# Twelve modulation pieces summed on VectorE instead of TensorE, and ScalarE's first work reordered, in a hybrid attention and mixture-of-experts layer

**Profiler page.** One profiled execution on the slowest core, in us unless ns is written; L12 is line 12 of the kernel. 1 busy time (PEld: TensorE's weight loads), 2 busy tenths in 40 slices (PEclk: granted clock), 3 DMA queues, 4 the chain that ended last, 5 costly groups with the idle time before them and its releaser, 6 DMA issues.

```text
span 930.1 us, 11727 instructions
## 1 busy us (share of the span) xinstructions
PE 877.5 (94%) x4406; PEld 513.7 (55%) x4406; DVE 420.8 (45%) x820; ACT 236.4 (25%) x377; POOL 90.5 (10%) x158
## 2 busy tenths in 40 slices
PE   2899999999999999999899999999999989898887
PEld 2666788988877665688444344434434433333333
DVE  2541555545476446643744434434433434333325
ACT  3442332346557453413100000000000000000340
POOL 2100211300000000412001011001001101010100
PEclk9999999999999999999999999999999999999999
DMA  9987765420342204643989999999999999999996
GB/s 312 352 266 243 255 232 187 187 86 13 114 114 86 91 0 181 254 199 110 367 343 418 421 421 421 420 421 421 422 422 422 422 420 422 421 422 422 421 415 262
DMA packets 67631, 275.05 MB, mean 296 GB/s; under 512 B 8757, under 2 KB 29757, under 8 KB 40453
## 3 DMA queue, kind: packets, MB, share of 16 engines
q1 hardware_dynamic: 62132, 264.67, 72.1%
q0 software_dynamic: 3952, 9.19, 2.6%
q10 hardware_dynamic: 1504, 0.61, 0.3%
HBM read 263.71 MB, written 14.70 MB: 299 GB/s over the span
## 4 chain that ended last, share of the span: by engine, by line
PE 77%; DMA 8%; SPq 8%; DVE 3%; ACT 3%; issue 1%; ACTq 0%; DVEq 0%
PE ps L728 27%; PE ps L1127 17%; PE ps L1146 9%; DMA arena<-in_w_expert_down 7%; SPq L458 6%; PE ps L1101 5%; DMA arena<-in_w_ada 2%; PE ps L935 2%; PE ps L675 1%; PE ps L927 1%; PE ps L1111 1%; PE ps L846 1%; PE ps L891 1%; PE ps L1136 1%; PE ps L881 1%
## 5 line engine op out<-in xcount | busy, mean ns | idle before, releaser
L1127 PE MATMUL ps<-arena,hT 128*64 128x512 f32 x1024 | 229.2, 596 | 5.3 <-DMA arena<-in_w_expert_up 4.6
L1127 PEld LDWEIGHTS ps<-arena,hT 128*64 128x64 f32 x1024 | 69.7, 137 | 147.2 <-issue 132.9
L1146 PE MATMUL ps<-arena,hT 128*64 128x512 f32 x512 | 116.9, 598 | 12.4 <-DMA arena<-in_w_expert_down 12.3
L2066 DVE TENSOR_SCALAR hT<-hT 128x256 f32<-128x256 f32 x32 | 9.4, 293 | 238.6 <-ACT hT L1517 238.6
L728 PE MATMUL ps<-slot_r,xs_r 128*128 128x512 f32 x320 | 106.2, 404 | 0.7 <-issue 0.7
L728 PE MATMUL ps<-xs_r,slot_r 128*128 128x512 f32 x320 | 101.4, 398 | 2.9 <-DVE hT_r L1631 1.7
L728 PE MATMUL ps<-slot_r,hT_r 128*128 128x512 f32 x224 | 88.1, 393 | 0.0
L728 PEld LDWEIGHTS ps<-slot_r,xs_r 128*128 128x128 f32 x320 | 77.3, 262 | 10.9 <-issue 2.6
L1146 PEld LDWEIGHTS ps<-arena,hT 128*64 128x64 f32 x512 | 34.1, 136 | 74.1 <-issue 58.5
L1513 ACT ACTIVATE hT<-ps,slot_rstd 128x512 f32<-128x512 f32 x32 | 22.0, 687 | 200.9 <-PE ps L1101 200.9
L728 PEld LDWEIGHTS ps<-xs_r,slot_r 128*128 128x128 f32 x320 | 58.1, 188 | 18.2 <-issue 3.4
(11 more groups left out here) (304 smaller groups left out, 1028.4 us busy)
## 6 DMA issues: line engine op xcount, KB each, us to landing
arena<-in_w_expert_gate SPq DMA_DIRECT2D x64, 1024.0 KB, 24.7
arena<-in_w_expert_up SPq DMA_DIRECT2D x64, 1024.0 KB, 26.8
arena<-in_w_expert_down SPq DMA_DIRECT2D x32, 2048.0 KB, 29.5
xn<-in_w_ada SPq DMA_DIRECT2D x16, 1024.0 KB, 4.9
arena<-in_w_in SPq DMA_DIRECT2D x12, 1024.0 KB, 8.4
arena<-in_w_ada SPq DMA_DIRECT2D x8, 1024.0 KB, 12.0
arena<-in_w_branch_gate SPq DMA_DIRECT2D x4, 2048.0 KB, 8.4
xs<-in_x SPq DMA_DIRECT2D x8, 512.0 KB, 7.9
```

The lines of the kernel that those rows point to most:

```text
L1127: mm = pe.matmul(ps[64 * h:64 * h + 64, 2, :], xeT[:, xb, k, CAP * j:CAP * (j + 1)], w_gu(b)[:, :, k, 256 * h:256 * h + 256], start=(k == ...
L1146: mm = pe.matmul(ps[64 * h:64 * h + 64, 4, :], hhT[:, f % 2, 64 * (f // 2):64 * (f // 2) + 64], w_dn(b)[:, f, h * CH:(h + 1) * CH], start= ...
```

**Timings so far.**

| what | value |
|---|---|
| time, median of 3 runs | 933.72 us (933.02 to 936.42) |
| the profiled execution's own time | 931.92 us |
| its span | 930.1 us |
| TensorE matmul busy | 877.5 us (94%) |
| VectorE busy | 420.8 us (45%) |
| ScalarE busy | 236.4 us (25%) |
| granted TensorE clock | 0.999 |
| TensorE busy, 20-us windows from 40, 60, 80, 100, 120, 140 us | 17.63, 19.77, 20.00, 20.00, 20.00, 20.00 us |
| VectorE busy, the same windows | 10.32, 5.04, 5.58, 12.57, 9.57, 11.44 us |
| loads of a modulation piece (1024 KB), issue to landing, median | 4.9 us |
| DMA from 500 to 700 us | 421 GB/s |

**Reference program.**

```python
c_act = silu(c)
mod = c_act @ w_ada + b_ada
shift1, scale1, gate1, shift2, scale2, gate2 = split(mod, 6)
h = rms_norm(x, g_norm_mix) * (1 + scale1) + shift1
proj = h @ w_in                                # 3072 columns: q, k, v of two attentions
# dilated attention (q/k norm, partial rotary: cos, sin of the positions) and stick-breaking attention
g_dil, g_sb = split(sigmoid(h @ w_branch_gate), 2)
merged = g_dil * (o_dil @ w_branch_dil) + g_sb * (o_sb @ w_branch_sb)
x = x + gate1 * (merged @ w_out)
h2 = rms_norm(x, g_norm_ffn) * (1 + scale2) + shift2
x = x + gate2 * moe(h2)                        # 32 experts, 2 per token
```

**Patch.** Pieces 0 to 11 are no longer multiplied on TensorE: VectorE multiplies each by its column of `c` and adds it to a running sum in SBUF, behind the units that `ADA_AFTER` names. A product with ones sums each round's result over the partitions (`ada_total`); pieces 12 to 15 stay on TensorE, behind units 18, 20, 21 and 22. The first nine pieces come through two slots. ScalarE makes the second half of the first high split before its sixth chunk of `h`, and the sine behind the evictions of units 0 to 2. SyncE issues the second bias load. The zeros that clear a buffer in HBM are read from the space of the last gate, once all units are done.

```diff
+        zeros = gT[:, 2 * KC - 1, :]
...
-        zeros = xnf[:, 2048 - CH:2048]
...
+        ada_slots = [ada_slot, arena[:, base + 1024:base + 3072]]
+        ada_sum = [arena[:, base + 4096:base + 6144], arena[:, base + 8192:base + 10240]]
+        TWO_SLOTS, ON_DVE = 9, 12
...
+            def load_ada(n):
+                if n == 1:
+                    sp.wait_ge(ada_used, KC)
+                if n >= 2:
+                    sp.wait_ge(ada_acc, min(n - 1 if n < TWO_SLOTS else n, ON_DVE))
+                if n > ON_DVE:
+                    sp.wait_ge(ada_used, KC + 2 + n - ON_DVE)
...
+            load_cols(1)
+            load_ada(0)
+            load_ada(1)
+            sp.wait_ge(first_T, 5)
+            load_bias(sp, 1)
+            load_cols(2)
+            for n in range(2, 6):
+                load_ada(n)
+            load_cols(3)
+            for n in range(6, 9):
+                load_ada(n)
+            load_cols(4)
+            load_ada(9)
+            load_cols(5)
+            load_ada(10)
...
-            pool.wait_ge(ada_used, 3 * KC)
+            columns(1)
+            pool.wait_ge(ada_used, KC + 2 + 2 * KC - ON_DVE)
+            pool.wait_ge(proj_done, NU)
             link(pool.memset(zeros, 0.0))
...
+            def ada_total(r):
+                pe.wait_ge(mod_rows, 4 + r)
+                pe.wait_ge(ada_acc, KC if r == 0 else ON_DVE)
                 for j in range(4):
+                    mm = pe.matmul(ps[32 * j:32 * j + 32, 7, :], one[:, 0:32], ada_sum[r][:, j * CH:(j + 1) * CH],
+                                   start=True, stop=(r == 0), tile_position=(0, 32 * j))
+                mm.then_inc(ada_used, 1)
+
+            ON_PE = {2 * KC + 2: 12, 2 * KC + 4: 13, 2 * KC + 5: 14, 2 * KC + 6: 15}
...
-            ada_more(0)
...
-                if u <= 2 * KC:
-                    ada_more(u - 1)
+                if u == KC + 2:
+                    ada_total(0)
+                if u == 2 * KC + 2:
+                    ada_total(1)
+                if u in ON_PE:
+                    ada_piece(ON_PE[u])
...
             for cc in range(KC):
+                if cc == KC - 2:
+                    split_hi(0, 1)
...
-            split_hi(0, 1)
-
-            act.wait_ge(trig_arg, 1)
-            act.activation(cos16[:, :, 0:HALF], cos_arg, ACT.Sin).then_inc(trig_ok, 1)
-            act.activation(sin16[:, :, HALF:ROPE_DIM], sin_arg, ACT.Sin).then_inc(trig_ok, 1)
-            exp_and_ln()
-            act.wait_ge(first_T, 5)
-            load_bias(act, 1)
...
             for u in range(NU):
                 ch, t = divmod(u, NT)
+                if u == 3:
+                    act.wait_ge(r_arg, 1)
+                    act.activation(cos16[:, :, 0:HALF], cos_arg, ACT.Sin).then_inc(trig_ok, 1)
+                    act.activation(sin16[:, :, HALF:ROPE_DIM], sin_arg, ACT.Sin).then_inc(trig_ok, 1)
+                    exp_and_ln()
...
+            ADA_AFTER = {2: (0, 1, 2, 3), 5: (4,), 6: (5, 6), 8: (7,), 11: (8,), 12: (9,), 15: (10,), 16: (11,)}
+
+            def ada_piece(n):
+                r, k = divmod(n, KC)
+                dve.wait_ge(ada2_in[ada_place(n)], ada_load(n))
+                w, total, c_k = ada_slots[ada_place(n)], ada_sum[r], crep[:, k, 0:1]
+                if k == 0:
+                    ins = dve.tensor_scalar(total, w, c_k, None, ALU.mult)
+                else:
+                    ins = dve.scalar_tensor_tensor(out=total, in0=w, scalar=c_k, in1=total, op0=ALU.mult, op1=ALU.add)
+                ins.then_inc(ada_acc, 1)
...
-                if u in (KC, 2 * KC):
-                    mod_round(u // KC)
+                if u in (KC + 3, 2 * KC + 7):
+                    mod_round(1 if u < 2 * KC else 2)
...
                 if t in (1, 2):
                     split_lo(ch + 1, t - 1)
+                for i in ADA_AFTER.get(u, ()):
+                    ada_piece(i)
```

More of the change, by code:

```diff
@@ L183, in hybrid_layer, with ada_place, ada_load @@
         gate1b = arena[:, 5 * SLOT_W + 2 * KC * P:5 * SLOT_W + 2 * KC * P + D]
+        ada_slots = [ada_slot, arena[:, base + 1024:base + 3072]]
+        ada_sum = [arena[:, base + 4096:base + 6144], arena[:, base + 8192:base + 10240]]
+        TWO_SLOTS, ON_DVE = 9, 12
+        def ada_place(n):
+            return n % 2 if n < TWO_SLOTS else 0
+        def ada_load(n):
+            return 16 * sum(ada_place(i) == ada_place(n) for i in range(n + 1))
         def ada_first(j):
@@ L260, in hybrid_layer @@
         ada_in = [sem(f"ada_in{k}") for k in range(8)]
-        ada2_in = sem("ada2_in")
+        ada2_in = [sem(f"ada2_in{i}") for i in range(2)]
+        ada_acc = sem("ada_acc")
         w_ld = [sem(f"w_ld{j}") for j in range(10)]
@@ L276, in hybrid_layer @@
         cols_ok = sem("cols_ok")
-        trig_arg, trig_ok = sem("trig_arg"), sem("trig_ok")
+        trig_ok = sem("trig_ok")
         ss_ok, var_ok, seed_ok, xn_ok = sem("ss_ok"), sem("var_ok"), sem("seed_ok"), sem("xn_ok")
@@ L296, in hybrid_layer @@
         rstd_ok = sem("rstd_ok")
-        lo_last = sem("lo_last")
         x1t_ps, x1t_dve, x1t_act, lg_ps = sem("x1t_ps"), sem("x1t_dve"), sem("x1t_act"), sem("lg_ps")
@@ L415, in _, with load_cols @@
             sp.wait_ge(hT_ps, KC)
[L416 to L420, removed]
-                lo = 2048 * (1 + n // KC)
[L422 to L430, removed]
-                    sp.wait_ge(proj_done, NT * (ch - 2))
-                    load_half(ch, n % NT)
+            def load_ada(n):
[5 more added lines that the diff above has]
+                    sp.wait_ge(ada_used, KC + 2 + n - ON_DVE)
+                lo = 2048 * (1 + n // KC)
+                sp.dma_start(ada_slots[ada_place(n)], ada_rows[:, n % KC, lo:lo + 2048]
+                             ).then_inc(ada2_in[ada_place(n)], 16)
+            def load_cols(ch):
+                if ch >= 3:
+                    sp.wait_ge(proj_done, NT * (ch - 2))
+                for half in range(2):
+                    load_half(ch, half)
+            load_cols(1)
[13 more added lines that the diff above has]
+            load_ada(10)
+            sp.wait_ge(mod_out, 16)
+            sp.wait_ge(gates_kept, 1)
+            load_bias(sp, 2)
+            load_ada(11)
+            load_ada(12)
             for j in range(4):
+                if j == 1:
+                    for n in range(13, 2 * KC):
+                        load_ada(n)
                 if j < 2:
@@ L566, in _ @@
                 m, t, ch = u - QK_FIRST, u % NT, u // NT
-                if m == 1:
+                if m == 4:
                     columns(0)
-                if m == KC + 2:
-                    columns(1)
                 tt = t + (NT if ch != C_QK0 else 0)
@@ L670, in _ @@
             pe.wait_ge(consts, 6)
-            def ada(lhs_k, rhs, first, last):
+            def ada_total(r):
+                pe.wait_ge(mod_rows, 4 + r)
+                pe.wait_ge(ada_acc, KC if r == 0 else ON_DVE)
                 for j in range(4):
-                    mm = pe.matmul(ps[32 * j:32 * j + 32, 7, :], crep[:, lhs_k, :], rhs[:, j * CH:(j + 1) * CH],
-                                   start=first, stop=last, tile_position=(0, 32 * j))
+                    mm = pe.matmul(ps[32 * j:32 * j + 32, 7, :], one[:, 0:32], ada_sum[r][:, j * CH:(j + 1) * CH],
[3 more added lines that the diff above has]
+            def ada_piece(n):
+                pe.wait_ge(ada2_in[ada_place(n)], ada_load(n))
+                for j in range(4):
+                    mm = pe.matmul(ps[32 * j:32 * j + 32, 7, :], crep[:, n % KC, :],
+                                   ada_slots[ada_place(n)][:, j * CH:(j + 1) * CH],
+                                   start=False, stop=(n == 2 * KC - 1), tile_position=(0, 32 * j))
                 mm.then_inc(ada_used, 1)
@@ L729, in split_product @@
                 return mm
[L731 to L737, removed]
             pe.wait_ge(whi_ok, 1)
@@ L1098, in gather @@
                         else:
-                            pe.wait_ge(lo_last, 1)
+                            pe.wait_ge(rk_in, 3)
                     for part in (xs_r, xn_r):
@@ L1353, in store_qk @@
                     dst = QT if ch == C_QRES else KT
+                    if t == 0 and ch == C_QRES:
+                        act.wait_ge(ada_acc, TWO_SLOTS - 1)
+                    if t == 0 and ch == C_KRES:
+                        act.wait_ge(ada_used, KC + 1)
                     act.activation(dst[:, 2:6, t * P:(t + 1) * P], src, ACT.Copy).then_inc(qk_stored, 1)
@@ L1365, in _ @@
                 elif ch == C_VRES:
+                    if t == 0:
+                        act.wait_ge(ada_used, KC + 2)
                     act.activation(VR[:, t, :], bank, ACT.Copy).then_inc(proj_act, 1)
@@ L1379, in gate_exp_ @@
                 act.wait_ge(gate_ps, f + 1)
+                if f == 2 * KC - 1:
+                    act.wait_ge(zero_out, 16)
                 act.activation(gT[:, f, :], ps[:, gate_bank(f), :], ACT.Exp, scale=-1.0).then_inc(gate_exp, 1)
```

(25 more changed lines are left out.)

**After the run.** The edit saved 0.8% of the run time.

| | before | after |
|---|---|---|
| time, median | 933.37 us (932.30 to 936.42) | 926.60 us (924.29 to 929.75) |
| ratio to before, 95% interval | | 0.992 (0.990 to 0.994) |
| the profiled execution's own time and span | 931.92, 930.1 us | 929.75, 927.9 us |
| mean granted TensorE clock, profiled execution | 0.999 | 0.984 |
| first score matmul of the attention | 198.69 us | 188.60 us |

A forecast was written before the change was run, and what follows sets the result against it. TensorE was taken to bound the projection stage that the change touches. From 933.7 us, less 10.6 us (8.0 for eight pieces, 2.6 for the hole), plus 1.2 us for waits: 924.3 us, range 921.8 to 927.8.

The forecast's parts named there:

- eight pieces of 1.00 us, 8.0 us: Projection, behind the fourth unit's start: eight modulation pieces leave TensorE's chain at 1.00 us each, 8.0 us.
- The hole: Projection, before the fourth unit: waits for ScalarE holding the first two pieces; fourth unit starts near 54.1 us, 2.6 us gained.
- VectorE as the near pace: Ninth to nineteenth unit: VectorE, 6.35 us with split or sum, nearly sets the pace; 1.2 us back for chunk-start waits.
- the forecast's 9.4 us: Projection's net gain: 10.6 us from pieces and hole, less 1.2 us taken back for waits at chunk starts.
- The feared case: Five sums among query/key units: VectorE waits for each landing, 36 us, TensorE feels some 15, about 938 us; slower 0.02.
- the whole stream moves forward: Expert stage: TensorE's progress releases the weight loads, so an earlier attention stage should move the whole weight stream forward.

The follow-up runs named there:

- a fifth profile: Changed kernel with seven products in the idle stretch at 277 us and 121 small ones at the head of TensorE's program: 925.28 us, ratio 0.990.
- the filled stretch that also frees the loop: Changed kernel with only seven unread products of 512 columns added in TensorE's idle stretch at 277 us: 923.66 us, ratio 0.989.

**Why the prediction was right in what leaves the path and short in what came back.**

The forecast was 924.3 us, with 921.8 to 927.8 us; measured were 926.6 us, and 927.9 us in a second set of six executions. What made the kernel faster is what was forecast: eight modulation pieces and a hole of some 2 us left TensorE's path in the projection, and the first score matmul starts 10.1 us earlier (188.60 us for 198.69). What kept the time above the forecast is mainly what it did not look at: TensorE's later code, which nobody edited, stands elsewhere in the program. That the time still fell inside the range is in part luck: the sum had no term for this loss, and the second set lies just above the range's end.

- **The pieces.** The step "eight pieces of 1.00 us, 8.0 us" was right in kind and too small: a unit with its piece took 6.67 us and takes 5.51 us without, so a piece was worth 1.16 us and eight 9.3 us. With the sums alone, and ScalarE's order as before, the first score matmul came 7.4 us earlier (191.34 us): 9.3 us, and 0.2 us won ahead of the fourth unit, less 2.2 us of new waits at chunk starts.
- **The hole.** Forecast 2.6 us, measured 2.3 us (the fourth unit starts near 54.4 us for 56.70). VectorE's second split of the weights into high and low parts moved 0.64 us and not 1.18 us, since ScalarE's earlier split waited for its load until 42.05 us and pushed the last chunks of `h` back. To count the first two pieces with the hole was right: with ScalarE's new order alone, all pieces left on TensorE, the fourth unit started 1.3 us later than before and the kernel took 935.1 us for 933.5, no gain.
- **VectorE as the near pace.** The forecast took back 1.2 us for waits at chunk starts. The first profile shows 1.14 and 1.10 us for the 0.23 and 0.43 us of before, 1.6 us more; each ends as VectorE's split of that chunk ends (107.48 and 133.62 us). A second profile shows 0.81 and 0.82 us, 1.0 us more. A sum takes 2.35 us, near the estimate of 2.3. So 9.3 and 2.3 us less 1.6 us make 10.0 of the 10.1 us; the forecast's 9.4 us came close because its errors partly cancel: the pieces too small by 1.3 us, the hole too large by 0.3 us, the waits too small by 0.4 us. The feared case, VectorE held up by each landing so that TensorE waits, shows in one load of one profile, that with the small products at the head, at 1.9 us.
- **The step that failed: "the whole stream moves forward".** It was taken for granted that 10 us won at 188 us arrive at the end. In the first profile 5.4 us arrive at the expert stage, 5.1 us at the last wait for a down product's weights and 2.2 us at the end. Three things took them.

**The last branch waits for code.** From the last wait for a down product's weights to the end the changed kernel takes 43.4 us, and 43.2 to 43.4 us in three more profiles with the same last stage, for 40.5 us before: TensorE waits 1.95 us ahead of its last products, for nothing that the profile shows, and its clock is lower behind that. In a fifth profile the wait was 1.8 us, the clock did not fall, and the stage took 42.1 us, so the wait makes some 1.6 us of the loss and the clock the rest. With 160 instructions put back at the head of the program, 80 small products that end before TensorE's next loads land, the stage took 40.5 us again and the wait was gone. The change had taken just that many from the program.

**The expert loop's second pass waits for code.** TensorE's expert loop runs twice over twelve experts. Ahead of the nineteenth expert, where the second pass begins, the changed kernel waits 11.24 us, and 39 packets of instructions are fetched for 30: from 680 to 870 us ten, where the kernel before has none. With the 160 instructions back, or with 14 others ahead of the loop, there are 30 packets and no such wait; with 256 others, a whole packet, the wait is back. Most of it hides, for the weights' loads, 421 GB/s without a gap, set the end of that stage: from its first product to the last wait for a down product's weights the four profiles with the wait take 442.8, 443.2, 444.8 and 445.1 us, the four without it 441.5 to 442.6. By the means it costs 1.7 us (an estimate from four profiles each).

The Trainium skill, Runtime: NRT & Kernel Launch, section "Instruction fetch mechanics", says that instructions come in blocks of 16 KB, 256 at a time, and that a taken branch to a block not at hand waits for a fetch. By the packets (0.64 MB in 39) the block size agrees, and both waits stand behind a branch, the loop's and the one over the code for further rounds. The section counts as at hand a window of two blocks; there the trace differs, for a pass of the loop is some 770 matmuls and as many weight loads, six blocks' worth, and the kernel before went back over them with no packet from 680 to 870 us. The section gives no length for the wait; 1.95 and 11.24 us are this case's.

**The clock, by chance, at 280 us.** TensorE idles 1.82 us before the first suffix sums, in both kernels. In the first profile of the changed kernel the clock then ran at its lower level, 1.2 GHz, for most of 281 to 291 us and 4.7 us went; in the second it did not fall there. In twelve executions with seven products put into that stretch the mean clock was steady (0.997 to 0.999, or 0.990 to 0.992 with the long wait), while without them it spread over 0.984 to 0.992. The kernel before with ScalarE's new order alone, whose TensorE program is unchanged, had such a fall behind the same stretch in its profile (a mean of 0.83 from 290 to 300 us), so the change is not needed for it. In the kernel before itself no profile caught one, but 7 of 32 executions have a mean clock of 0.992 to 0.994, and they are among its longest, 935 to 940 us. In the changed kernel 5 of 10 have 0.984 to 0.987; whether the fall has become more frequent is not shown.

The sizes fit together. Against the second set's 927.9 us, the code put back is worth 4.2 us (923.7 us), the filled stretch without moving the code 2.7 us (925.3 us), the filled stretch that also frees the loop, with the wait of the last branch left, 4.3 us (923.7 us); against the first set each is 1.3 us less. With both cures, not tried together, the estimate from their sum is 921 to 922 us, some 12 us under the kernel before.

What stays open: which of the program's blocks TensorE still held at the two branches was not seen, only that packets and waits come and go together with the place of the code. A pass of the loop fills a little over six packets, so its start decides how many it touches; that this number decides is a guess that fits the runs. How often the clock falls at 280 us is known from mean clocks alone, not from a trace of each execution.

**What to carry to other kernels.**

When a change takes instructions out of an engine's program ahead of a loop or a branch, look at the instruction queue's packets and at idle time marked "issue" behind the branches before you judge the change; some small instructions where the engine waits anyway can put the code back, and by trial, since a whole packet of them brought both waits back here. Time won in one stage is worth what reaches the end: follow it by three or four marks through the trace. An idle stretch counts as a gain only when nothing already lies in it.

**What the runs showed of the hardware.**

- Fourteen instructions added ahead of a loop, or 160, took away a wait of 11 us hundreds of microseconds later, and 9 of 39 instruction packets with it; 256 did not.
- That wait falls while the weights' loads run at 421 GB/s; the wait behind the last branch, at 910 us, is 1.95 us.
- On VectorE the first sum of a round, a product with one column (128x2048, float32), takes 1.28 us; the product and sum of the same shape takes 2.35 us.
